# Retention's norm root moved between the two parts of GpSimd's second turning back, with ScalarE's squares ahead of an exponential

**Profiler page.** One profiled execution on the slowest core, in us unless ns is written; L12 is line 12 of the kernel. 1 busy time (PEld: TensorE's weight loads), 2 busy tenths in 40 slices (PEclk: granted clock), 3 DMA queues, 4 the chain that ended last, 5 costly groups with the idle time before them and its releaser, 6 DMA issues.

```text
span 682.3 us, 6399 instructions; the slowest of 8 cores (674.5 to 682.3 us)
## 1 busy us (share of the span) xinstructions
PE 531.8 (78%) x1998; PEld 275.9 (40%) x2018; DVE 452.5 (66%) x1113; ACT 170.0 (25%) x395; POOL 225.8 (33%) x204
## 2 busy tenths in 40 slices
PE   2999999999977999885975775766786776757765
PEld 0466566455455648852422232322332323223322
DVE  3889915999998577349477477476377386485434
ACT  4676452012032102241112022021021021021112
POOL 0137431200288002332533432332332342433310
PEclk9999989999988799997977876796776787887898
DMA  8996115559977274999999999999999999999993
GB/s 226 324 298 229 62 32 149 221 167 326 340 277 247 101 263 165 277 341 333 338 333 330 339 330 332 333 336 333 333 336 337 333 337 333 333 334 335 333 329 161
DMA packets 31137, 191.37 MB, mean 280 GB/s; under 512 B 3584, under 2 KB 3840, under 8 KB 9984
## 3 DMA queue, kind: packets, MB, share of 16 engines
q0 software_dynamic: 18432, 134.23, 58.3%
q1 hardware_dynamic: 11664, 55.03, 24.1%
q10 hardware_dynamic: 1008, 1.71, 1.1%
HBM read 190.43 MB, written 0.52 MB: 280 GB/s over the span
## 4 chain that ended last, share of the span: by engine, by line
DMA 31%; PE 29%; DVE 25%; issue 7%; POOL 4%; ACT 3%; SPq 0%; POOLq 0%; DVEq 0%; ACTq 0%
DMA rows<-in_experts,idx 25%; PE main L1004 11%; PE main L1202 4%; PE main L944 3%; PE main L943 3%; DVE junk L1656 3%; PE main L945 3%; DMA x_turned<-in_x_turned 2%; DMA wf_gate<-in_units 2%; DMA stage<-in_split_units 1%; DVE match L1642 1%; DVE match L1643 1%; DVE x_split L1292 1%; DVE chosen L1644 1%; PE misc L1138 1%
## 5 line engine op out<-in xcount | busy, mean ns | idle before, releaser
L1004 PE MATMUL main<-rows,diag 128*128 128x512 f32 x508 | 267.3, 690 | 109.9 <-ACT diag L715 109.9
L1656 DVE CUSTOM_DVE_ANT_0 junk<-rows,x_expert 128x1024 f32<-128x1024 f32 x128 | 154.3, 1226 | 128.2 <-DMA rows<-in_experts,idx 127.9
L685 POOL DMA_INDIRECT rows<-in_experts,idx x128 | 139.3, 1089 | 252.2 <-PE main L1004 194.9
L1004 PEld LDWEIGHTS main<-rows,diag 128*128 128x128 f32 x508 | 110.5, 222 | 266.8 <-issue 135.7
L943 PE MATMUL main<-w,x_split 128*128 128x512 bf16 (+1 forms) x183 | 64.9, 354 | 15.9 <-DVE w L1296 12.9
L917 ACT ACTIVATE gel<-hid 128x4 f32<-128x4 f32 (+2 forms) x37 | 7.6, 205 | 250.8 <-DVE hid L1656 250.8
L944 PE MATMUL main<-w,x_split 128*128 128x512 bf16 (+1 forms) x191 | 67.7, 354 | 0.5
L945 PE MATMUL main<-w,x_split 128*128 128x512 bf16 (+1 forms) x191 | 67.7, 354 | 0.1
L715 ACT ACTIVATE diag<-con,fac 128x128 f32<-128x128 f32 x127 | 41.0, 390 | 8.3 <-DVE fac L1258 8.1
L1301 DVE TENSOR_TENSOR wf_gate<-wf_gate 128x2048 bf16<-128x2048 f32 x12 | 32.2, 2699 | 8.2 <-DMA wf_gate<-in_units 8.2
L943 PEld LDWEIGHTS main<-w,x_split 128*128 128x128 bf16 x192 | 19.1, 100 | 32.4 <-issue 13.2
(11 more groups left out here) (364 smaller groups left out, 711.5 us busy)
## 6 DMA issues: line engine op xcount, KB each, us to landing
wf_gate<-in_units SPq DMA_DIRECT2D x12, 1024.0 KB, 11.4
wf_wq<-in_units SPq DMA_DIRECT2D x8, 1024.0 KB, 9.5
x_rows<-in_x_rows SPq DMA_DIRECT2D x8, 512.0 KB, 12.5
wf_br<-in_units SPq DMA_DIRECT2D x4, 1024.0 KB, 13.3
wf_out<-in_units SPq DMA_DIRECT2D x4, 1024.0 KB, 10.7
stage<-in_split_units SPq DMA_DIRECT2D x12, 256.0 KB, 11.0
more_stage<-in_split_units SPq DMA_DIRECT2D x12, 256.0 KB, 10.4
x_turned<-in_x_turned SPq DMA_DIRECT2D x5, 512.0 KB, 13.7
```

Of the source, the lines that this page charges most:

```text
L685: pool.indirect_dma_start(buf[n % NBUF][:, :], None, ins["experts"], bass.IndirectOffsetOnAxis(idx[:, n:n + 1], 0)).then_inc(got[n % NBUF] ...
L1004: mm = pe.matmul(sum_ps[j][:, :], diag[:, n % 8, :], buf[n % NBUF][:, D + j * HALF:D + (j + 1) * HALF], start=False, stop=n == SLOTS - 2)
L1656: dve.tensor_tensor_reduce(junk[:, n % 2, :], buf[n % NBUF][:, 0:D], xe[:, :], 1.0, 0.0, ALU.mult, ALU.add, hid[:, n:n + 1]).then_inc(dott ...
```

**Starting point.**

- time before, median of 3 runs: 685.09 us (684.96 to 686.84)
- the profiled execution, its own time: 684.08 us
- its span, slowest core (core 6): 682.3 us
- spans of the other cores: 674.5 to 681.7 us
- busy share PE / DVE / ACT / POOL: 78% / 66% / 25% / 33%
- chain that ended last: DMA 31%, PE 29%, DVE 25%, issue 7%, POOL 4%, ACT 3%
- 195 to 215 us: DVE / POOL busy: 17.99 / 19.71 of 20 us
- 300 to 682 us: DMA share: 0.96

**Reference program.**

```python
ret = _retention(q_r, k_r, v_r)
ret = ret * lax.rsqrt(jnp.mean(ret * ret, axis=-1, keepdims=True) + EPS)
ret = ret.reshape(bsz, seq, RET_V_WIDTH) * jax.nn.silu(g_r.astype(jnp.float32))
ssm = _s5(u_s5, ...)      # associative scan of x = lam * x + bu, then y = Re(C x) + D u, gelu, GLU
mattn = _memory_attention(q_m, k_m, v_m)
gate_r, gate_s, gate_m = jnp.split(jax.nn.sigmoid(gates), N_BRANCHES, axis=-1)
merged = (gate_r * (ret @ w_branch_ret[l])
          + gate_s * (ssm @ w_branch_s5[l])
          + gate_m * (mattn @ w_branch_mem[l]))
h = h + (merged @ w_out[l])
h = h + _peer(_rms_norm(h, norm_ffn[l]), ...)   # 8 heads, top 16 of 16384 experts each
return _rms_norm(h, norm_final)
```

**Patch.** Two entries are added to the list of steps. GpSimd's part of `mix` (wait for the sums of squares, root, factor) now stands after the three multiplications of the second `unturn` and ahead of its other three instructions; before, it stood after all six. ScalarE's part of `mix` (four squares with sums) now stands ahead of the exponentials of `ascore` 1; before, it stood behind them. VectorE and TensorE keep their order, and no instruction is added or removed.

```diff
-    ("lo", "g", 0, 4), ("carry",), ("scan", 0), ("v", 7), ("state", 6), ("bu", 0), ("q", 7), ("unturn", 1, 0), ("unturn", 1, 1), ("scan", 1),
+    ("lo", "g", 0, 4), ("carry",), ("scan", 0), ("v", 7), ("state", 6), ("bu", 0), ("q", 7), ("unturn", 1, 0), ("pool", ("mix",)), ("unturn", 1, 1), ("scan", 1),
     ("gate", 3), ("bu", 1), ("g", 7), ("qkturn", 1), ("qkturn", 0), ("stateout",), ("ascore", 0), ("score",), ("dve", ("g", 7)),
-    ("lo", ("gate", 4), 0, 4), ("ascore", 1), ("lo", ("gate", 4), 4, 4), ("lo", ("gate", 5), 0, 4), ("mixed",), ("lo", ("gate", 5), 4, 4),
+    ("lo", ("gate", 4), 0, 4), ("act", ("mix",)), ("ascore", 1), ("lo", ("gate", 4), 4, 4), ("lo", ("gate", 5), 0, 4), ("mixed",), ("lo", ("gate", 5), 4, 4),
     ("lo", ("out", 0), 1, 1), ("lo", ("br", 0), 0, 4), ("mix",), ("aturn", 0), ("late",), ("act", ("aturn", 1)), ("retained",), ("gate", 4),
```

**Predicted.** Around 200 us the chain was taken to run on GpSimd: turning back, root, then ScalarE's scaling, TensorE's turn and y. With y about 2.4 us sooner, 685.1 - 2.4 = 682.7 us, range 680.6 to 685.1 us.

**Effect.** The kernel now needs 0.52% less time.

| | before | after |
|---|---|---|
| time, median (lowest to highest), runs side by side | 684.47 us (681.98 to 686.84) | 680.87 us (678.95 to 683.39) |
| ratio | | 0.9948, 95% interval 0.9928 to 0.9969 |
| span of the profiled execution | 682.3 us | 678.9 us (core 2) |
| spans of the other cores | 674.5 to 681.7 us | 670.4 to 677.1 us |

The account below looks back on a forecast made before the run.

Parts of the forecast that it names:

- What limits GpSimd here: Around 200 us GpSimd's long instructions go forward only when VectorE makes no low parts; one of 1.26 us took 6.57.
- How much later the turning back ends: The root costs GpSimd's turning back one or two slots, so it ends at 216.8 to 218.2 instead of 215.24 us.
- When y begins: TensorE's step y begins about 2.4 us sooner (1.6 to 3.0), and all up to the experts' gathers shifts along.
- The clock: Shorter TensorE idle time before y might keep its clock on some cores, up to 3 us more there.
- ScalarE's squares: Squares done near 201.3 us; the root then uses a gap before 202.38 us or sticks until about 207.5 us.
- The other side: Root's small instructions each held up by another low part, VectorE's later low parts delay the branches: 686.5 us; slower 0.08.

**Why the prediction was right, and where its terms were off.**

**Main cause.** Before the change, TensorE's step y of the SSM (32 matmuls), whose input is GpSimd's turning back (six long instructions on 128x512 numbers), stood in TensorE's order behind the turn of the retained heads, and that turn waited for a root that GpSimd made only after the turning back. From the end of the turning back to y's first matmul went 3.95 us on average over the cores. The change puts the root in front of the last three instructions of the turning back; the end of the turning back then comes 0.9 us later, but y begins 0.15 us behind it. So y begins 2.9 us sooner (21.3 instead of 24.2 us after the second turning back's first instruction). Everything up to the experts' gathers follows y, and the gathers keep the DMA busy until the end (417.6 us from the first gather to the last instruction before, 417.7 us after): they begin 3.7 us sooner, and the kernel takes 680.87 instead of 684.47 us, ratio 0.9948 (0.9928 to 0.9969). That it is the wait in front of y is shown in two ways. With GpSimd's entry alone y begins at the same 21.3 us and the ratio is 0.9965 (0.9945 to 0.9986). And with GpSimd left as before and only y put ahead of the heads' turn, the ratio is 0.9938 (0.9916 to 0.9959).

**What limits GpSimd here: right, with one exception.** The prediction read that GpSimd's long instructions make no headway while VectorE makes low parts (its subtractions that split f32 weights for the bf16 matmuls, 2.6 us each). After the change it holds for short ones too: two instructions on 128x4 numbers, 0.20 us each when undisturbed, lasted 4.99 and 5.02 us and ended with the low parts. The Trainium skill (SBUF — State Buffer, section "SBUF: two separate sides") has VectorE and GpSimd share one pair of ports as an exclusive lock: against a GpSimd operation that reads SBUF, a VectorE operation with two SBUF inputs either gets the pair for its whole instruction or waits for the whole of the other's. The trace agrees for these two instructions. For the instruction between them, the power that takes the root (1.03 us), it does not: a low part that began 0.37 us after the power took 2.60 us, as undisturbed, and there the measurement decides.

**How much later the turning back ends: too pessimistic.** The prediction gave the root one or two slots between low parts and let the turning back end 1.6 to 3.0 us later. It was 0.9 us. It had read core 6, where two of the last three long instructions were done ahead of the last low part; on the seven other cores only one was, as the second (6.72 us on core 2) ended 1.09 us behind that part in any case. So on these cores little more than one long instruction moved from ahead of the last low part to behind it, 1.4 us. And 0.5 us came back: before, the long instruction that ran in the gap between two low parts held the next one up (3.14 us with its wait); the power that runs there now did not (2.60 us). The two together give the 0.9 us. On core 6 three instructions did follow the last low part, as forecast, but that part itself ended 1.7 us sooner after the turning back's first instruction (17.3 instead of 19.0 us).

**When y begins: right in kind, and inside the band by two misses that partly cancel.** Foreseen were 2.4 us (1.6 to 3.0), measured 2.9 us. The prediction took 2.2 us off the wait of 4.56 us that it read on core 6, for the later end of the turning back; 1.1 us were to be taken off, so here it had 1.1 us too little gain. But the wait itself was 3.95 us on average, 0.6 us less than on core 6. Together they leave the forecast 0.5 us short.

**The clock: seen, but not in the sum.** The prediction said that a shorter idle time might keep TensorE's clock on some cores, up to 3 us there, and left it out because the slowest core need not be one. The sum lacked this term. Of the 1.2 us by which the measured gain (3.6 us) passes the forecast one (2.4 us), 0.5 us are y's start and the rest fits the clock; the time, 680.87 us, came out just inside the range, whose lower end was 680.6 us. On average y got 1.0 us faster (6.87 to 5.87 us), with 3.7 us on one core and 7.0 us on three, and this is part of the gain: y's earlier start gives 2.9 us and its speed 1.0 us, of which 3.7 us are left at the gathers. The slowest core of the profiled execution was indeed none that kept the clock: on core 2 y took 7.0 us. Where TensorE was given 7 spare matmuls for the wait that the change leaves, the clock stayed at 1.00 through y on seven of eight cores, y took 3.8 us on average and the time was 679.03 us against 680.86 us of the change on the same chip. Idle time directly ahead of y is not all that counts: with y put ahead of the heads' turn, the clock fell 1.8 us into y on two cores whose TensorE had been busy without a break up to y. Which cores lose the clock is not explained by these runs. The Trainium skill (TensorE: Matmul & The Clock Gate, section "What's actually happening") has two levels of the clock, 1.2 GHz when idle and 2.4 GHz after sustained work; the windows show these two, 0.50 in y behind 1.7 us of idle time on core 2 and 1.00 in y behind the spare matmuls on core 5.

**ScalarE's squares: counted on, without effect.** The prediction began its account of the root with squares that end early thanks to ScalarE's new order, near 201.3 us or 6.2 us after the turning back's first instruction. They do: 6.0 us on average, 2.6 us sooner than before. But on seven of eight cores the root's first instruction then waits for the same pair of low parts as without it. With ScalarE's entry alone the ratio was 1.0011 (0.9998 to 1.0023), and without it nothing was lost in y's start (21.32 us both times). The ratio without it, 0.9965, and the one of the whole change, 0.9948, are from two chips and have overlapping intervals, so a small share in the time is not excluded by them.

**The other side: part of it happened.** The strongest counter-case was that each small instruction is held up by another low part, with 686.5 us. On seven of the eight cores the first was held up just so, and on all eight the third, and on the seven all three long instructions of the turning back came after the last low part. The slowdown did not follow, because the three long instructions behind the last low part run undisturbed: from the end of that part to y's first matmul it is now 3.8 us, against 6.2 us before. VectorE's later low parts did not delay the branches where y was slow, as VectorE still waited 2.51 us for y's result on core 2. On core 5, where y took 3.7 us, one of them did: VectorE's sum began 1.06 us behind y's end.

**What to carry to other kernels.**

Where two inputs of an in-order engine come from one other engine, look at which step stands first in the order: the wait that matters is the sum of all that the first step needs, even if the second one has been ready for long. The fix can be on either engine, and putting the consumer's steps in another order gave 0.9938 here, against 0.9965 for the producer's on the same chip, with overlapping intervals. When an edit shortens an idle time of TensorE, count the clock in what follows as a term of its own, read from rows at either level; and test each entry of a double edit alone, since one of the two may do nothing. Read a pattern of two engines that hold each other up on several cores before pricing it: the slowest core's was the exception here.

**What the runs showed of the hardware beyond that.**

- GpSimd's power on 128x4 numbers (1.03 us, 205.40 to 206.43 us on core 2) did not hold a VectorE low part off that began at 205.77 us (2.60 us, as undisturbed), while before the change the end of a GpSimd subtraction on 128x512 numbers in the same gap made it 3.14 us.
- Behind an idle time of 1.6 to 1.7 us of TensorE the clock fell to 0.50 before or during y on seven of eight cores; with seven spare matmuls (1.73 us) in that time it was 1.00 through y on seven of eight. With TensorE busy up to y it still fell inside y on one core of that run, 2.8 us after y's start, and on two cores of the run with y ahead of the heads' turn, 1.8 us after it.
- A 128x128 f32 matmul took 0.235 us at the full clock (14 in 3.29 us, two records each).
